# Every second octet's gate one-hots built by GpSimd and ScalarE in place of VectorE

### What is the reference?

```python
def block_fn(xb):
    ...
    cidx = (i1[..., :, None] * PEER_NKEYS + i2[..., None, :]).reshape(...)
    top_s, pos = lax.top_k(cand, PEER_TOPK)
    idx = jnp.take_along_axis(cidx, pos, axis=-1)
    gates = jax.nn.softmax(top_s, axis=-1)
    u_rows = p['peer_u'][idx]
    act = jax.nn.gelu(jnp.einsum('phkd,pd->phk', u_rows, xb).astype(jnp.float32))
    coef = (gates * act).astype(xb.dtype)
    return jnp.einsum('phk,phkd->pd', coef, p['peer_v'][idx])
```

### What was edited?

The octets with odd numbers (`MINE`, ten in a turn) get their valued one-hots in a tile of their own, `gaa`, with two buffers. GpSimd computes (iota - index) for the octet in one operation and squares it in a second; ScalarE then computes relu(value - value x square) token by token, eight operations of 128 x 128, which leaves the value where the index agrees and zero elsewhere. VectorE keeps `gb` of all octets and `ga` of the even ones. ScalarE also makes a negated copy of the values before the loop starts, in two more copies, and the loops of ScalarE and GpSimd are unrolled. ScalarE's operations for an octet of its own stand in its program ahead of the copies of the first two banks of each group of four.

```diff
@@ -1824,8 +1824,25 @@
                 in_offset=bass.IndirectOffsetOnAxis(ap=spi[:, tile % NST, j:j + 1], axis=0)
             ).then_inc(w_row[row_slot[n]], 16)
 
-        at6 = [p6at]
-        pairT = sb("pairT", [P, 2, DT], at=[const_at + C_LEVEL * 4])
+        MINE = tuple(range(1, OCTS, 2))
+        NMINE = len(MINE)
+        NO = OCTS - NMINE
+
+        def mine(o):
+
+            return MINE.index(o) if o in MINE else None
+
+        def theirs(o):
+
+            return o - sum(m < o for m in MINE)
+
+        assert NMINE % 2 == 0 and NO % 2 == 0
+        at6 = [const_at + C_LEVEL * 4]
+        pairT = sb("pairT", [P, 2, DT], at=at6)
+        negT = sb("negT", [P, DT], at=at6)
+        assert at6[0] <= const_at + C_IOTA * 4
+        at6 = [p6at - NTT * 3 * H * TOPK * 4]
+        gaa = sb("gaa", [P, 2, OCT, NKEY], at=at6)
         valueT = sb("valueT", [P, DT], at=at6)
         slotT = [pairT[:, 0, :], pairT[:, 1, :], valueT[:, :]]
         ga = sb("ga", [P, 2, OCT, NKEY], at=at6)
@@ -1835,6 +1852,7 @@
             S = Sems()
             S.tr, S.trev, S.a = sems(c6, "p6_tr", "p6_trev", "p6_a")
             S.b, S.mm, S.ev, S.out0, S.out1 = sems(c6, "p6_b", "p6_mm", "p6_ev", "p6_out0", "p6_out1")
+            S.aa, S.dist, S.diff = sems(c6, "p6_aa", "p6_dist", "p6_diff")
             s_out = [S.out0, S.out1]
 
             with nc.Block() as block:
@@ -1856,17 +1874,23 @@
                             pe.transpose(gps[:, k, t * CH:(t + 1) * CH], slots[:, NST + t, k, :], ident)
                         m = pe.transpose(gps[:, 3, k * TS:(k + 1) * TS], slots[0:TS, NCH, k, :], const[0:TS, 0:TS])
                     m.then_inc(S.tr, 1)
-                    pe.wait_ge(S.trev, 6)
+                    pe.wait_ge(S.trev, 8)
                     with pe.Fori(0, NGB // 4) as i:
                         for o in range(OCTS):
-                            pe.wait_ge(S.a, i * OCTS + (o + 1))
+                            j = mine(o)
+                            if j is None:
+                                left = ga[:, theirs(o) % 2]
+                                pe.wait_ge(S.a, i * NO + (theirs(o) + 1))
+                            else:
+                                left = gaa[:, j % 2]
+                                pe.wait_ge(S.aa, i * NMINE + (j + 1))
                             pe.wait_ge(S.b, i * OCTS + (o + 1))
                             for q in range(2):
                                 bank = 2 * o + q
                                 pe.wait_ge(S.ev, i * QUADS + (bank + 1))
                                 for t in range(QUAD):
                                     m = pe.matmul(gps[:, bank % 4, t * NKEY:(t + 1) * NKEY],
-                                                  gb[:, o % 2, q * QUAD + t, :], ga[:, o % 2, q * QUAD + t, :],
+                                                  gb[:, o % 2, q * QUAD + t, :], left[:, q * QUAD + t, :],
                                                   start=True, stop=True)
                                 m.then_inc(S.mm, 1)
 
@@ -1877,9 +1901,26 @@
                     for k in range(3):
                         act.copy(slotT[k][:, 0:DT - TS], gps[:, k, 0:DT - TS]).then_inc(S.trev, 1)
                         act.copy(slotT[k][:, DT - TS:DT], gps[:, 3, k * TS:(k + 1) * TS]).then_inc(S.trev, 1)
-                    with act.Fori(0, NGB // 4) as i:
+                        if k == 2:
+                            act.activation(negT[:, 0:DT - TS], gps[:, 2, 0:DT - TS], ACT.Copy, scale=-1.0
+                                           ).then_inc(S.trev, 1)
+                            act.activation(negT[:, DT - TS:DT], gps[:, 3, 2 * TS:3 * TS], ACT.Copy, scale=-1.0
+                                           ).then_inc(S.trev, 1)
+                    act.wait_ge(S.trev, 8)
+                    for i in range(NGB // 4):
                         for n in range(QUADS):
                             b, q = n // QPB, n % QPB
+                            j, half = n // 4, n % 4
+                            if half == 0:
+                                act.wait_ge(S.dist, i * NMINE + j + 1)
+                            if half < 2:
+                                for t in range(half * QUAD, half * QUAD + QUAD):
+                                    at = i * TURN + MINE[j] * OCT + t
+                                    out = gaa[:, j % 2, t, :]
+                                    m = act.activation(out, out, ACT.Relu, bias=slotT[2][:, at:at + 1],
+                                                       scale=negT[:, at:at + 1])
+                                if half == 1:
+                                    m.then_inc(S.aa, 1)
                             if q == 0:
                                 act.wait_ge(s_out[b % 2], i * 32 + (b // 2 * 16 + 16))
                             act.wait_ge(S.mm, i * QUADS + (4 + n + 1))
@@ -1898,6 +1939,20 @@
 
                     for n in range(RING0):
                         fetch(pool, n, None)
+                    pool.wait_ge(S.trev, 8)
+                    full = [P, OCT, NKEY]
+                    for i in range(NGB // 4):
+                        for j in range(NMINE):
+                            at = i * TURN + MINE[j] * OCT
+                            out = gaa[:, j % 2]
+                            if i or j > 1:
+                                before = i * QUADS + 2 * MINE[j - 2] if j > 1 else (i - 1) * QUADS + 2 * MINE[j - 2]
+                                pool.wait_ge(S.mm, before + 4 + 2)
+                            pool.tensor_tensor(out, bc(const[:, C_IOTA:C_IOTA + NKEY].unsqueeze(1), full),
+                                               bc(slotT[0][:, at:at + OCT].unsqueeze(2), full),
+                                               ALU.subtract).then_inc(S.diff, 1)
+                            pool.wait_ge(S.diff, i * NMINE + j + 1)
+                            pool.tensor_tensor(out, out, out, ALU.mult).then_inc(S.dist, 1)
 
                 @block.vector
                 def _(dve):
@@ -1912,11 +1967,12 @@
                         for o in range(OCTS):
                             dve.wait_ge(S.mm, i * QUADS + (2 * o + 2))
                             second(dve, i, o, S.b)
-                            for t in range(OCT):
+                            for t in range(OCT if mine(o) is None else 0):
                                 at = bass.ds(i * TURN + (o * OCT + t), 1)
-                                m = dve.tensor_scalar(ga[:, o % 2, t, :], const[:, C_IOTA:C_IOTA + NKEY],
+                                m = dve.tensor_scalar(ga[:, theirs(o) % 2, t, :], const[:, C_IOTA:C_IOTA + NKEY],
                                                       slotT[0][:, at], slotT[2][:, at], ALU.is_equal, ALU.mult)
-                            m.then_inc(S.a, 1)
+                            if mine(o) is None:
+                                m.then_inc(S.a, 1)
```

### Where does the old version spend its time?

One profiled execution on the slowest core, in us unless ns is written; L12 is line 12 of the kernel. 1 busy time (PEld: TensorE's weight loads), 2 busy tenths in 40 slices (PEclk: granted clock), 3 DMA queues, 4 the chain that ended last, 5 costly groups with the idle time before them and its releaser, 6 DMA issues. The chain is left out here.

```text
span 4192.0 us, 66396 instructions
## 1 busy us (share of the span) xinstructions
PE 3686.4 (88%) x24394; PEld 3427.8 (82%) x24394; DVE 3025.2 (72%) x4791; ACT 1445.7 (34%) x1837; POOL 2043.1 (49%) x1144
## 2 busy tenths in 40 slices
PE   6776999999998898987679999999988888898986
PEld 3335999999997797987579989988988888898986
DVE  4767666566664224898968877877878888888886
ACT  5665444334442114223323333333332222223222
POOL 2333322122224233324057777777776777677772
PEclk9997999999998898998999999999999999999998
DMA  7892222222222222223599999999999999999994
GB/s 294 340 350 84 88 86 82 77 87 83 72 70 98 79 96 107 75 74 111 157 345 415 410 418 412 413 411 407 414 392 401 417 396 418 413 413 413 409 413 166
DMA packets 256180, 1090.23 MB, mean 260 GB/s; under 512 B 25352, under 2 KB 78856, under 8 KB 176392
## 3 DMA queue, kind: packets, MB, share of 16 engines
q1 hardware_dynamic: 170512, 543.60, 34.9%
q0 software_dynamic: 73728, 536.90, 31.1%
q10 hardware_dynamic: 11776, 7.52, 0.6%
HBM read 1047.54 MB, written 40.40 MB: 260 GB/s over the span
## 5 line engine op out<-in xcount | busy, mean ns | idle before, releaser
L248 POOL TENSOR_TENSOR wlo<-raw,whi 128x1024 fp32r<-128x1024 f32 x551 | 1340.6, 2437 | 1295.0 <-ACT whi L244 1289.8
L244 ACT CAST whi<-raw 128x1024 fp32r<-128x1024 f32 x670 | 699.1, 1050 | 1289.8 <-DMA raw<-in_u 535.9
L2114 PE MATMUL gps<-chi,whi 128*128 128x320 f32 x2048 | 653.4, 319 | 104.5 <-DVE outacc L2243 85.9
L263 PE MATMUL gps<-hi_d,whi 128*128 128x320 f32 x2048 | 654.0, 319 | 92.7 <-DVE wlo L253 62.8
L263 PE MATMUL gps<-lo_d,whi 128*128 128x320 f32 x2048 | 644.8, 315 | 0.0
L263 PE MATMUL gps<-hi_d,wlo 128*128 128x320 f32 x2048 | 644.3, 315 | 0.0
L2114 PE MATMUL gps<-clo,whi 128*128 128x320 f32 x2048 | 642.1, 314 | 0.0
L2114 PE MATMUL gps<-chi,wlo 128*128 128x320 f32 x2048 | 641.7, 313 | 0.0
L2201 DVE SCALAR_TENSOR_TENSOR dps<-ring,coef,dps 128x2048 f32<-128x2048 f32 x252 | 591.6, 2348 | 4.0
L2188 DVE CUSTOM_DVE_ANT_0 ring<-ring,dps 128x2048 f32<-128x2048 f32 x256 | 581.9, 2278 | 0.0
L280 PE MATMUL gps<-act_hi,whi 128*128 128x288 f32 x2080 | 477.5, 311 | 42.6 <-DVE act_lo L511 9.1
(11 more groups left out here) (386 smaller groups left out, 5883.0 us busy)
## 6 DMA issues: line engine op xcount, KB each, us to landing
raw<-in_u SPq DMA_DIRECT2D x256, 512.0 KB, 10.3
raw<-in_v SPq DMA_DIRECT2D x256, 512.0 KB, 8.8
wada<-in_w_ada SPq DMA_DIRECT2D x96, 1024.0 KB, 6.9
raw<-in_w_in SPq DMA_DIRECT2D x96, 512.0 KB, 3.5
gateD<-gst SPq DMA_DIRECT2D x8, 2560.0 KB, 9.9
gate<-gateD SPq DMA_DIRECT2D x32, 640.0 KB, 12.5
raw<-in_w_out SPq DMA_DIRECT2D x32, 512.0 KB, 3.7
raw<-in_w_q SPq DMA_DIRECT2D x32, 512.0 KB, 3.9
```

Source lines behind the costliest of these rows:

```text
L244: act.copy(whi[:, k.slot, :], raw_of(k)).then_inc(W.hi, 1)
L248: pool.tensor_tensor(wlo[:, k.slot, :], raw_of(k), whi[:, k.slot, :].bitcast(F32), ALU.subtract).then_inc(W.lo, 1)
L263: m = pe.matmul(gps[:, bank, 0:DT], w, x[:, kt, :], start=(kt == 0 and n == 0), stop=(kt == KT - 1 and n == 2))
L2114: m = pe.matmul(gps[:, 2 + dt, 0:DT], w[:, slot, cols], x[:, buf, c, :], start=(c == 0 and n == 0), stop=(c == NG - 1 and n == 2))
```

### How long did it take before?

| | |
|---|---|
| time, median of 3 runs | 4175.19 us (4168.81 to 4181.39) |
| the profiled execution's own time | 4193.91 us |
| its span in the profile | 4192.0 us |
| gate-matrix stage, from the first `gb` operation to the last ScalarE copy | 1976.8 to 2108.6 us of the span |
| busy in the window 2040 to 2072 us | PE 20.22, DVE 31.70, ACT 11.49, POOL 0.00 us of 32 |
| share of DMA engines in that window | 0.53 |

### What happened to the run time?

New time over old: 1.023, so slower.

The changed kernel takes 4274.67 us (median; 4272.17 to 4277.78) against 4178.29 us, a ratio of 1.023 with a 95% interval of 1.0218 to 1.0242. It is about 96 us slower, where the forecast of 4224 us meant about 49 us, and it lies outside the forecast's range of 4205 to 4242 us.

What follows compares the result with a forecast made beforehand. VectorE was taken to bound the gate stage; mutual blocking with GpSimd makes it 177 us against 127, +50 us, about 1 us added for copies and ScalarE, about 2 given back: 4224 us, range 4205 to 4242.

Steps and rivals of the forecast that it cites:

- VectorE sets the pace, and the stage's length goes whole into the end.: Gate stage: VectorE builds gb and ga every 3.19 us, 40 octets, 127 us; the next stage waits for the last gate store.
- The two engines do not run side by side on such operands.: Gate stage: VectorE and GpSimd wait for each other; a 0.47 us tensor_scalar took 2.55 us when meeting a GpSimd tensor_tensor.
- The price of a GpSimd operation, 2.38 us: Gate stage: each added 128x1024 GpSimd operation takes 2.38 us, two a pair of octets, about 4.7 us, 94 us in all.
- The pair costs nearly the sum of the two engines: Gate stage: a pair of octets costs 4.4 us of VectorE plus 4.5 us of GpSimd, 8.9 us; twenty pairs 177 us.
- The forecast's other side, 4148 us if the engines ran side by side: Gate stage: GpSimd's 4.8 us a pair sets the pace, 31 us less, some 4 us filling back; faster by over 0.3%: 0.07.

### Why the prediction had the direction right and the size wrong

The change made the kernel 96 us slower. Its main cause is that GpSimd and VectorE hold each other off in the gate stage, which grew by 66 us, from 131.8 to 197.8 us. Two opposite experiments show it. 40 GpSimd operations added to the old kernel, with nothing reading their output, made the stage 78.5 us longer (131.8 to 210.3 us) and the kernel about 79 us slower. With TensorE's instructions as before the change, the same 40 operations left out of the changed kernel made the stage 49.5 us shorter (191.1 to 141.6 us). All that VectorE saves, when `ga` of 20 octets is taken away, is about 2 us for each pair of octets (one kept, one moved), 41 us. The other 32 us lie in the stage behind: ten more register instructions of TensorE shifted its code, and the code of a loop was then fetched again in every turn.

- **"VectorE sets the pace, and the stage's length goes whole into the end."** Right. VectorE was busy 99.7 of 100 us there, and the next stage still began its first gate load when the last store had landed, 10.5 us after ScalarE's last copy before and after the change.
- **"The two engines do not run side by side on such operands."** Right, and it decided the direction. Eight `tensor_scalar` of `ga` take 2.13 us alone and 5.44 us when two GpSimd operations run. Without GpSimd's operations they take 2.13 us again. The Trainium skill, "SBUF — State Buffer", section "Who interferes with whom", says that a VectorE instruction in a two-port mode, or with two SBUF inputs against a GpSimd operation that reads SBUF, contends with GpSimd for a shared port pair: whichever is issued first has it for its whole instruction, and the other fully blocks. The traces agree for both operations of this stage, `gb` with two SBUF inputs (two of them 5.74 us in place of 2.4) and `ga` (5.44 us in place of 2.13); that the `tensor_scalar` of `ga` ran in a two-port mode is not shown directly.
- **The price of a GpSimd operation, 2.38 us, was too high for this place.** It was taken from an operation of the same size on other tiles. Here it takes 1.90 us alone, and the pair of them blocks VectorE for 3.3 us (5.44 less 2.13), not 4.5 us. Over the whole stage VectorE was busy 156.5 us, and 93.7 us without GpSimd's operations: 3.1 us a pair. With 4.4 us of VectorE's own work that makes at most 7.7 us a pair, where 8.9 us were forecast, some 24 us too much over 20 pairs.
- **"The pair costs nearly the sum of the two engines": the step that failed inside the stage.** It put VectorE's wait for TensorE at nothing. The stage took 9.9 us a pair (197.8 us for 20), not 8.9. In the changed kernel TensorE waits up to 5 us for a blocked `ga`, its granted clock falls (0.77 in place of 1.00 in the middle of the stage), an octet takes up to 3.8 us in place of 2.05, and VectorE waits 36.4 us for the buffers that TensorE has not released, where it waited 0.9 us before. With eight extra matmuls for each pair, which kept TensorE busy, the granted clock in the stage was 1.00 and the stage took 164.7 us in place of 191.1; of these 26 us about 11 are less waiting of VectorE for TensorE, and the rest is mostly less hold-off, since part of GpSimd's work then fell into VectorE's waits. How much of it is the clock by itself is not shown. The overestimate of the point above and this omission partly cancelled, which is luck: the stage was forecast to grow by about 50 us and grew by 66 us.
- **That nothing changes outside the stage was taken for granted: the step that failed outside it, and the larger miss, 32 us.** The new waits gave TensorE ten more register instructions. They moved a loop of the next stage, and three branches back to the start of that loop took about 6 us each in place of 0.2 us; TensorE stood still up to 9 us each time, and all DMA traffic of the core fell to nearly nothing for about 5 us at the first of them. With TensorE's old instructions and all the rest of the change the kernel took 4241.28 us, a ratio of 1.0136 in place of 1.0230. With the old work and TensorE's new instructions it took 4210.07 us, a ratio of 1.0075. The trace shows the reason: the queue that carries instructions brought 34 packets in this loop in place of 7, 27 more for three branches back, and none after the first turn where the branches are fast. The Trainium skill, "Runtime: NRT & Kernel Launch", section "Instruction fetch mechanics", says that code is fetched in blocks of 16 KiB ahead of need, and that a taken branch whose target is not held any more forces a fetch before the engine goes on. The trace agrees, with 0.56 MB in 34 packets, some 16 KB each. Why ten instructions decide whether the loop's code stays held was not taken apart.
- **The forecast's other side, 4148 us if the engines ran side by side, left ScalarE out.** With GpSimd's operations removed altogether the stage took 141.6 us, 10 us more than before and not some 27 us less. ScalarE sets the pace there: its eight operations take 3.3 us a pair, they stand in its program between the copies, and it then has to wait for TensorE on the octet that it has just made. That chain costs 6.36 us a pair, the same as VectorE's two octets cost before. The 100 us that were expected for the stage without GpSimd's operations made the same mistake.

The sum of what was measured, by differences of single profiled executions: 10 us for the chain through ScalarE, which is what the stage without GpSimd's operations took more than before (141.6 less 131.8 us) although VectorE had less to do; 49.5 us for GpSimd's operations with all the waits that they cause (191.1 less 141.6 us), of which 26 us went away when TensorE was kept busy; 6.7 us between the two stages with the whole change (197.8 and 191.1 us), not taken apart; and 32 us for the branches. Together that is 98 us, beside 96 us by the medians.

### What carries over to other kernels?

Before moving work from VectorE to GpSimd, look in the trace for a place where the two meet on the same kinds of operand (here an fp32 `tensor_scalar`, and a `tensor_tensor` with both inputs in SBUF): if one stretches to the end of the other, then most of the moved work comes back as blocked time of VectorE (here 3.3 us a pair, where 2.0 us were saved). Then lay the new chain out engine by engine for one period, with ScalarE's program order and TensorE's clock in it; idle engines do not mean that a chain through them is short. And compare the durations of branches before and after any change that adds an instruction to an engine with long loops: a stage that nobody touched can pay for it.

### What did the runs show of the hardware beyond that?

- A backward branch of TensorE over a long loop takes 0.2 us or about 6 us, and ten instructions ahead of it decide which: with them the code of the loop was fetched again in every turn (7, 9, 8 and 10 packets of about 16 KB), without them only in the first (7 packets). In the changed kernel it was the first of three loops with the same body, with eight more matmuls ahead of ten octets in the loop of the gate stage it was the third (median 5.4 us, seven branches), and in the kernel before none. The price differs: the three slow branches of the first loop went with 32 us in the changed kernel and 22 us in the old one, the six of the third loop with only about 12 us.
- TensorE with more work finished sooner: with eight useless matmuls for each pair of octets its granted clock from 1984 to 2150 us was 0.94 in place of 0.79 (1.00 inside the stage), and the stage was 26 us shorter.
- A GpSimd `tensor_tensor` of 128x1024 took 1.90 us on these tiles and 2.41 us (median of 551, 2.33 to 3.67) on the weight tiles of other stages; the size alone does not price it.
